# Expert weights W1 read as 4 MB transfers into neighbouring slots of the weight ring

**Profiler page.** How to read it: one execution, slowest core, us unless ns; L and a number is a source line. 1 busy time by engine, 2 the same in 40 slices (tenths; PEclk the granted TensorE clock), 3 DMA queues, 4 the chain that set the end, 5 groups by cost and what they waited for, 6 DMA issues and landing times.

```text
span 1200.4 us, 13953 instructions
## 1 busy us (share of the span) xinstructions
PE 1149.3 (96%) x5620; PEld 541.5 (45%) x5620; DVE 319.2 (27%) x659; ACT 267.2 (22%) x371; POOL 208.3 (17%) x67
## 2 busy tenths in 40 slices
PE   9999999999999999999999999999999999999996
PEld 9888898987333333333333333333333333332321
DVE  2862255024211222122212211222122211222112
ACT  6654445452000111110110101111101101010001
POOL 6976898740000000000000000000000000000000
PEclk9999999999999999999999999999999999999998
DMA  9854765739999999999999999999999999999995
GB/s 337 280 166 173 263 245 185 255 140 397 423 430 427 427 427 429 429 429 429 428 428 429 429 428 429 428 429 429 429 428 429 429 428 428 429 429 428 429 426 244
DMA packets 55625, 453.16 MB, mean 378 GB/s; under 512 B 7014, under 2 KB 7596, under 8 KB 30252
## 3 DMA queue, kind: packets, MB, share of 16 engines
q1 hardware_dynamic: 55232, 452.20, 91.4%
q10 hardware_dynamic: 364, 0.54, 0.1%
HBM read 451.68 MB, written 1.05 MB: 377 GB/s over the span
## 4 chain that ended last, share of the span: by engine, by line
PE 80%; DMA 8%; DVE 5%; SPq 2%; issue 2%; ACT 2%; DVEq 0%; another core or an unknown queue 0%; POOL 0%; POOLq 0%
PE ps L1916 29%; PE ps L1962 17%; PE ps L1467 13%; DMA late<-in_w_e 8%; PE ps L1511 4%; PE ps L1881 3%; PE ps L1812 2%; SPq L414 2%; PE ps L1946 2%; PE ps L1679 2%; DVE middle L1365 2%; DVE middle L1374 2%; PE ps L1896 2%; ACT middle L863 1%; DVE middle L1382 1%
## 5 line engine op out<-in xcount | busy, mean ns | idle before, releaser
L1916 PE MATMUL ps<-late,middle 128*64 128x512 f32 x1024 | 227.6, 595 | 8.2 <-DMA late<-in_w_e 8.1
L551 POOL TENSOR_TENSOR pairs<-raw,pairs 128x2048 fp32r<-128x2048 f32 x42 | 197.3, 4711 | 62.4 <-ACT pairs L642 62.4
L591 POOL TENSOR_TENSOR normed<-normed,extra 128x512 f32<-128x512 f32 x1 | 1.3, 1266 | 925.4 <-ACT normed L900 925.4
L1916 PEld LDWEIGHTS ps<-late,middle 128*64 128x64 f32 x1024 | 71.2, 137 | 152.1 <-issue 134.5
L1467 PE MATMUL ps<-pairs,hT 128*128 128x512 f32 x576 | 133.6, 392 | 0.0
L863 ACT ACTIVATE middle<-middle 128x512 f32<-128x512 f32 x32 | 20.2, 631 | 467.6 <-DVE middle L1365 467.6
L1467 PEld LDWEIGHTS ps<-pairs,hT 128*128 128x128 f32 x576 | 107.5, 188 | 22.4 <-issue 0.5
L642 ACT ACTIVATE pairs<-raw 128x2048 fp32r<-128x2048 f32 x42 | 80.3, 1916 | 58.8 <-PE ps L1467 32.9
L1365 DVE TENSOR_SCALAR middle<-ps 128x512 f32<-128x512 f32 x32 | 22.2, 692 | 251.9 <-PE ps L1916 251.9
L1266 DVE TENSOR_TENSOR middle<-ps,g_ffn 128x512 f32<-128x512 f32 x32 | 22.1, 692 | 175.3 <-PE ps L1854 174.3
L1812 PE MATMUL ps<-normed,middle 128*64 128x512 f32 x248 | 65.3, 605 | 0.0
(11 more groups left out here) (248 smaller groups left out, 1073.4 us busy)
## 6 DMA issues: line engine op xcount, KB each, us to landing
late<-in_w_e SPq DMA_DIRECT2D x79, 2048.0 KB, 35.6
raw<-in_w_e SPq DMA_DIRECT2D x31, 2048.0 KB, 35.0
free_slot<-in_w_e SPq DMA_DIRECT2D x15, 2048.0 KB, 34.6
last_slot<-in_w_e SPq DMA_DIRECT2D x15, 2048.0 KB, 34.4
extra<-in_w_e SPq DMA_DIRECT2D x15, 2048.0 KB, 35.9
shared<-in_w_e SPq DMA_DIRECT2D x15, 2048.0 KB, 35.7
after_rows<-in_w_e SPq DMA_DIRECT2D x14, 2048.0 KB, 35.7
raw<-in_w_in SPq DMA_DIRECT2D x18, 1024.0 KB, 5.9
```

What stands on the lines that cost most here:

```text
L551: g.tensor_tensor(low, raw_half(m), high, ALU.subtract).then_inc(s["low_made"], 1)
L1916: last = M.matmul(ps[64 * j:64 * j + 64, HIDDEN_BANKS[h], :], xeT[:, c % 2 * W1_SUB + part, j0:j0 + SLOTS], w[:, h * D + j * HALF:h * D + ...
```

**Timings so far.**

| what | value |
|---|---|
| median of 3 runs | 1200.1 us (1200.08 to 1200.7) |
| the profiled execution | 1202.21 us, its span 1200.4 us |
| TensorE matmul busy | 1149.3 us, 96% of the span |
| VectorE, ScalarE, GpSimd busy | 319.2, 267.2, 208.3 us |
| moved by DMA | 453.16 MB in 55625 packets, mean 378 GB/s |
| main hardware queue | 91.4% of 16 DMA engines' span |
| median time from issue to landing of a 2 MB chunk | 34.4 to 35.9 us |
| granted TensorE clock | 0.996 of full speed |

**Computes.**

```python
    def expert_block(args):
        xblk, e = args
        hcat = xblk @ w1[e] + b1[e]                      # w1[e] is 1024 x 2048: 8.39 MB
        glu = jnp.minimum(hcat[:, :D_FF_EXPERT], SWIGLU_LIMIT)
        lin = jnp.clip(hcat[:, D_FF_EXPERT:], -SWIGLU_LIMIT, SWIGLU_LIMIT)
        act = (lin + 1.0) * glu * jax.nn.sigmoid(SWIGLU_ALPHA * glu)
        return act @ w2[e] + b2[e]                       # w2[e] is 1024 x 1024: 4.19 MB
```

**Patch.** From the fifth expert on, two neighbouring chunks of W1 are one transfer of 4 MB with 32 KB (four rows) for each partition, into two slots that lie side by side. It is issued once both slots have been used, and TensorE waits once, before the first of the two chunks. The last two W1 chunks of the very last expert stay single. The first four experts keep single 2 MB transfers; their W1 chunk is a 16 KB half of each 32 KB run. Buffers are laid out so that slots 0 and 1, 2 and 3, 6 and 7, 8 and 9 are neighbours, the slots' order and the order of the first loads are changed to suit, and the rows of the tokens and the gain are arranged in groups of four. Three semaphores are merged into others, with the same waits.

```diff
-        chunk_slots = ([free_slot[:], last_slot[:], extra[:], late_slot(memT_slot), raw_slot(1), shared[:], raw_slot(0)]
-                       + [late_slot(q) for q in pair_order] + [late_slot(hT_slot), after_rows[:]])
+        chunk_slots = ([last_slot, free_slot, extra, shared, raw_slot(0), raw_slot(1)] + [late_slot(q) for q in pair_order]
+                       + [late_slot(hT_slot), late_slot(memT_slot), after_rows[:]])
+        wide_slots = {0: last_slots[:], 2: extra_and_shared[:], 6: late[:, 0:2 * CHUNK], 8: late[:, 2 * CHUNK:4 * CHUNK]}
...
+            def wide_source(k, e):
+                rows_ = a["w_e1"][0, e, k // 2 * HALF:(k // 2 + 1) * HALF, :]
+                return rows_.rearrange("(p i) n -> p (i n)", i=2 * W1_SUB)
+
+            def load_wide(c, e):
+
+                slot = slot_of(c, False)
+                sp.dma_start(wide_slots[slot], wide_source(c % CHUNKS, e)).then_inc(chunk_full[slot], 16)
+
             def chunk_source(c, e):
 
                 k = c % CHUNKS
                 if k < W1_CHUNKS:
-                    rows_ = a["w_e1"][0, e, k * W1_SUB * P:(k + 1) * W1_SUB * P, :]
-                    return rows_.rearrange("(p i) n -> p (i n)", i=W1_SUB)
+                    return wide_source(k, e)[:, k % 2 * CHUNK:(k % 2 + 1) * CHUNK]
...
                     before = FIRST_CHUNKS + m - N_CHUNK_SLOTS
+                    wide = c < W1_CHUNKS and not (is_last and c >= 2)
+                    if wide and c % 2 == 0:
+                        continue
                     chunk_was_used(i * UNROLL + before // CHUNKS, before % CHUNKS)
-                    if is_last and m in LAST_CUT:
+                    if wide:
+                        load_wide(m - 1, e)
+                    elif is_last and m in LAST_CUT:
                         load_cut_chunk(m, e)
...
             def first_gather(t, blocks=range(4)):
                 for q in blocks:
                     for j in range(2):
-                        first = j * HALF + q // W1_SUB * W1_SUB * P + q % W1_SUB
+                        first = j * HALF + q
                         last = M.matmul(ps[:, GATHER_BANK, q * P + j * SLOTS:q * P + (j + 1) * SLOTS],
-                                        normed[:, t, first:first + W1_SUB * (P - 1) + 1:W1_SUB], take[:, t, :],
+                                        normed[:, t, first:first + 4 * (P - 1) + 1:4], take[:, t, :],
...
-            def chunk_arrived(i, c, step_is_first):
-
+            def chunk_arrived(i, c, step_is_first, is_last=False):
+
+                k = c % CHUNKS
+                if not step_is_first and k < W1_CHUNKS and k % 2:
+                    if is_last and k == W1_CHUNKS - 1:
+                        slot = slot_of(c, False)
+                        loads = FIRST_CHUNKS // N_CHUNK_SLOTS + 1 + sum(h % N_CHUNK_SLOTS == slot for h in HALVED_LOADS)
+                        pe.wait_ge(chunk_full[slot], 16 * loads)
+                    return
```

More of the change, by code:

```diff
@@ L177, in layer_program @@
         after_rows = sb("after_rows", [P, CHUNK])
-        free_slot = sb("free_slot", [P, CHUNK])
         with ExitStack() as early:
@@ L196, in layer_program @@
         normed = sb("normed", [P, TT, D])
-        extra = sb("extra", [P, CHUNK])
+        extra_and_shared = sb("extra_and_shared", [P, 2 * CHUNK])
+        extra, shared = extra_and_shared[:, 0:CHUNK], extra_and_shared[:, CHUNK:2 * CHUNK]
         side = extra[:, 0:HALF_CHUNK].rearrange("p (t d) -> p t d", t=TT)
         sgu_vectors = extra[:, HALF_CHUNK:CHUNK]
-        shared = sb("shared", [P, CHUNK])
         with ExitStack() as early:
@@ L211, in layer_program @@
         middle = sb("middle", [P, MIDDLE])
-        last_slot = sb("last_slot", [P, CHUNK])
+        last_slots = sb("last_slots", [P, 2 * CHUNK])
+        last_slot, free_slot = last_slots[:, 0:CHUNK], last_slots[:, CHUNK:2 * CHUNK]
         ident = sb("ident", [P, P])
@@ L310, in layer_program @@
             consts_made diag_made x1_ss x2_ss f_ss wsgu_masked x_sq x_std x_rstd mem_sq
-            mem_std mem_rstd mem_normed z_abs z_exp z_ln logs_made cum_made cum_exp cum_neg_exp cum_diff
+            mem_std mem_rstd mem_normed z_abs z_exp z_ln logs_made cum_made cum_exp cum_diff
             rest_exp keys_made r_sig r_gate sv_stat sv_mv sv_std sv_rstd sv_g sv_normed o_sq o_ss o_std o_rstd
@@ L317, in layer_program @@
             rows_high rows_made slot_gate_made actT_filled actT_made y_filled y_high y_low sums_made sums_begun chunk_used b1_high b1_split f_sq f_std f_rstd
-            last_part0 last_part1 f_stat f_mean f_made wr_scaled first_take0 gate_filled gated f_made_too f_scaled x2_normed_too""".split()
+            last_part0 last_part1 f_stat f_made wr_scaled first_take0 gate_filled gated f_made_too f_scaled x2_normed_too""".split()
         s = {n: sem(n) for n in names}
@@ L350, in layer_program @@
         hT_slot, memT_slot = N_PAIR_SLOTS, N_PAIR_SLOTS + 1
-        chunk_slots = ([free_slot[:], last_slot[:], extra[:], late_slot(memT_slot), raw_slot(1), shared[:], raw_slot(0)]
-                       + [late_slot(q) for q in pair_order] + [late_slot(hT_slot), after_rows[:]])
+        assert pair_order == list(range(N_PAIR_SLOTS)) and hT_slot == N_PAIR_SLOTS
+        chunk_slots = ([last_slot, free_slot, extra, shared, raw_slot(0), raw_slot(1)] + [late_slot(q) for q in pair_order]
+                       + [late_slot(hT_slot), late_slot(memT_slot), after_rows[:]])
+        wide_slots = {0: last_slots[:], 2: extra_and_shared[:], 6: late[:, 0:2 * CHUNK], 8: late[:, 2 * CHUNK:4 * CHUNK]}
         assert len(chunk_slots) == N_CHUNK_SLOTS and 2 * PIECE_HALF == CHUNK == 2 * DC * T
@@ L453, in _ @@
                 if n == 2 * PIECES.index("ga0"):
-                    load_chunk(0, 0, True)
+                    load_chunk(1, 0, True)
                 if n == 2 * PIECES.index("xv0"):
@@ L459, in _ @@
                     filled(sp, "vm11")
-                    load_chunk(3, 0, True)
+                    load_chunk(10, 1, True)
                 load_half(n)
@@ L468, in _ @@
                                      cols).then_inc(s["b1_in"], 16)
-                    load_chunk(1, 0, True)
+                    load_chunk(0, 0, True)
                 if n == 2 * PIECES.index("xv1"):
@@ L473, in _ @@
                     sp.wait_ge(s["r_gate"], 2)
-                    sp.dma_start(g_ffn[:].rearrange("p (b i) -> p b i", i=W1_SUB),
-                                 a["norm_ffn_g"][0].rearrange("(b p i) -> p b i", b=4, i=W1_SUB)).then_inc(s["gffn_in"], 16)
+                    sp.dma_start(g_ffn[:].rearrange("p (b i) -> p b i", i=2 * W1_SUB),
+                                 a["norm_ffn_g"][0].rearrange("(b p i) -> p b i", b=2, i=2 * W1_SUB)).then_inc(s["gffn_in"], 16)
                     for q in range(4):
@@ L479, in _ @@
             sp.wait_ge(s["low_made"], HALVES - 2)
+            load_chunk(5, 0, True)
+            filled(sp, "ao3")
+            load_chunk(3, 0, True)
+            sp.wait_ge(s["low_made"], HALVES)
             load_chunk(4, 0, True)
-            filled(sp, "ao3")
-            load_chunk(5, 0, True)
-            sp.wait_ge(s["low_made"], HALVES)
+            filled(sp, "x210")
             load_chunk(6, 1, True)
-            filled(sp, "x210")
+            sp.wait_ge(s["first_half_used"], len(PIECES))
             load_chunk(7, 1, True)
-            sp.wait_ge(s["first_half_used"], len(PIECES))
+            filled(sp, "x211")
             load_chunk(8, 1, True)
-            filled(sp, "x211")
             load_chunk(9, 1, True)
-            load_chunk(10, 1, True)
             sp.wait_ge(s["x2_normed"], 2)
@@ L696, in _ @@
             A.activation(ec, cum, ACT.Exp, scale=1.0 / TAU).then_inc(s["cum_exp"], 1)
-            A.activation(z, cum, ACT.Exp, scale=-1.0 / TAU).then_inc(s["cum_neg_exp"], 1)
+            A.activation(z, cum, ACT.Exp, scale=-1.0 / TAU).then_inc(s["cum_exp"], 1)
             high_parts("u", 0)
@@ L854, in copy_gathered @@
                 sc.wait_ge(s["gather_filled"], need)
-                by_part = gathered.rearrange("s (b i p) -> s b p i", b=W1_CHUNKS // 2, i=W1_SUB)
-                in_rows = ps[:, GATHER_BANK, :].rearrange("s (b p i) -> s b p i", b=W1_CHUNKS // 2, i=W1_SUB)
+                by_part = gathered.rearrange("s (i p) -> s p i", i=2 * W1_SUB)
+                in_rows = ps[:, GATHER_BANK, :].rearrange("s (p i) -> s p i", i=2 * W1_SUB)
                 A.activation(by_part, in_rows, ACT.Copy).then_inc(s["gather_copied"], 1)
@@ L1018, in _ @@
             filled(ve, "k")
-            ve.wait_ge(s["cum_neg_exp"], 1)
+            ve.wait_ge(s["cum_exp"], 2)
             ve.wait_ge(s["consts_made"], 1)
@@ L1409, in out_moments @@
                 ve.wait_ge(s["f_stat"], 2)
-                V.bn_aggr(mean, moments).then_inc(s["f_mean"], 1)
-                ve.wait_ge(s["f_mean"], 1)
+                V.bn_aggr(mean, moments).then_inc(s["f_stat"], 1)
+                ve.wait_ge(s["f_stat"], 3)
```

(2 more changed lines are left out.)

**Effect.** The kernel needs nearly the same time, 0.25% more.

The changed kernel took 1203.36 us (median of 8 runs, 1202.81 to 1205.84), the kernel before 1200.09 us (8 runs, 1200.03 to 1202.19). The ratio is 1.0025 with a 95% interval of 1.0016 to 1.0033, so the change costs 1.9 to 4.0 us. The stretches are therefore compared one by one.

The account below looks back on a forecast made before the run. The prediction took the DMA weight stream to bound the kernel in the experts, not TensorE. Its sum was 1200.1 - 3 (long transfers) + 4 (coarser wait at the end), about 1201.0 us, with a range of 1196.5 to 1203.5.

Parts of the forecast that it names:

- Within 0.2%: Whole kernel: the outcome that the changed kernel's time stays within 0.2% of the time before; chance 0.47.
- slower: Whole kernel: the outcome that the change makes it slower, beyond the band of 0.2%; chance 0.23.
- The start: First loads of the kernel: reordered, they move the same bytes; no cost was entered in the sum.
- the DMA engines set the pace: In the experts: DMA share 1.01 at 428 GB/s in every stretch; TensorE would bound some 7 to 9 us under today's time.
- The long transfers: 55 wide W1 loads, 231 MB or 538 us of stream: doubled runs save 0.4 to 0.8%, 2 to 4 us.
- 5 ns or more: DMA engines: estimated fixed cost of one packet, beside 612 ns for a 16 KB run on one engine.
- The coarse wait: Last expert: its first two W1 chunks land together, 4.9 us before the third, so the end loses some 4 us.
- The forecast's way to 1193 us: End of the kernel: if long runs lift the stream by over 1.5%, TensorE's lead never runs out and it bounds the end.

**Why the prediction was close and its sum was not.**

The forecast was 1201.0 us, 0.9 us over the time before; the kernel took 1203.36 us, 3.3 us over it. The range of 1196.5 to 1203.5 held it, barely, and by luck in part: no term of the sum stood for the cost that came. "Within 0.2%" had been the likeliest case, at 0.47, and "slower" had 0.23; the measured +0.25%, with an interval of 0.16 to 0.33%, lies across the line between the two.

- **The main cause of the slowdown was not in the sum.** It is the first expert's gather of token rows, which the new weight layout makes read every fourth float32 column as TensorE's stationary operand. Each of its 32 weight loads takes 329 ns in place of 197, the first expert starts 3.64 us later (297.89 against 294.25 us), and its slots are reloaded as much later. Put alone into the kernel before, this gather costs 0.30% (0.20 to 0.40%), 3.6 us; taken out of the changed kernel, it turns 1.0025 into 0.999 (0.9981 to 0.9998) of the time before. The forecast had quoted this line in the diff and gave it no price: it said of the start only that the reordered first loads move the same bytes. The bytes were the same, but the time of their issue was not. The start, put at nothing without a reason, was the step that failed.
- **A delay on TensorE became a delay of the stream.** At 297 to 309 us the DMA engines ran short of queued transfers and moved 319 GB/s in place of 418. From 400 us to 1170 us their share is 1.00 or 1.01, so the gap is never made good, though TensorE itself has a lead for the next 600 us: between 300 and 900 us it never waited for a weight transfer. The forecast that the DMA engines set the pace was right; it was not followed back to the moment when that pace begins.
- **The long transfers, forecast at 2 to 4 us, saved 3.7 us.** The stream runs at 430 in place of 428 GB/s from 340 to 1140 us, by these rounded rates 0.47% of 800 us, 3.7 us. The kernel before, made to wait for two chunks at a time but with its 2 MB transfers, took 1.0021 of the time before; the changed kernel with the old gather, which has that wait and the 4 MB transfers, 0.999. The 55 long transfers have 7040 runs fewer, on 16 engines, so 3.7 us are some 8 ns for a run (an estimate), where the forecast had put 5 ns or more. The Trainium skill, "DMA: Bandwidth & Descriptors", section "Where 436 GB/s comes from", gives 435.2 GB/s as the limit of the ports into SBUF; the trace agrees in so far as no slice of 30 us in the changed kernel is above 434, and by that limit there was little left to win over 428.
- **The coarse wait, forecast at 4 us, cost 2.5 us** (0.12 to 0.29%; 3.2 us by the medians) when TensorE was made to wait for two W1 chunks at a time in the kernel before. The chain shows the mechanism as it was put: from the landing of the last expert's second W1 chunk to the half of the product that VectorE takes first there are 14.1 us in place of 10.5.
- **The forecast's way to 1193 us, a stream faster by over 1.5% with TensorE as the limit, did not occur.** The stream gained 0.47%.

The terms, +3.6 for the gather, +2.5 for the coarse wait and -3.7 for the long transfers, add up to +2.4 us, where 0.25%, 3.0 us, was measured; the difference lies within the intervals. The last two terms share a run, the kernel before with the coarse wait, which drops out of the sum: what the sum tests is that the gather costs as much in the kernel before as in the changed one. That the gather costs 3.6 to 4 us while the stretch from 297 to 309 us accounts for 2.8 us of lost stream in one profile is seen in part. Two other executions with that gather had a fall of the granted clock to 0.50 as well: in the kernel before with the new gather alone the first expert's first slot was reloaded at 300.31 us, 4.15 us later than in the kernel before, and the stretch lost 4.1 us at 273 GB/s; in the changed kernel with 2 MB transfers it was reloaded at 302.63 us, 6.47 us later, and the stretch lost (418 - 246) x 12 / 428 = 4.8 us at 246 GB/s. How often the clock falls in the timed runs was not recorded by stretch, so that share stays open.

**What to carry to other kernels.**

When a kernel is bound by a stream of transfers, find the moment at which the stream becomes continuous: a microsecond that any engine loses there, by holding the first buffers longer, is paid in full at the end, while one lost in the middle, where the consumer has a lead, may be free (not tried here). When a weight layout is changed for longer transfers, price every access that mirrors it on the other operand; here a stride of 16 bytes on 32 weight loads cost 3.6 us, as much as 231 MB in 4 MB transfers had saved (3.7 us). Larger transfers are also larger waits, and they are paid where the last consumer has no later work to catch up in, here with 2.5 us.

**What the runs showed of the hardware.**

A float32 weight load of 128x128 took 188 to 193 ns with neighbouring columns (the kernel before, lines 1786 and 1800), in the median 196 to 197 ns with its columns 8 bytes apart, and 329 ns with 16 bytes. The Trainium skill, "SBUF — State Buffer", section "Specifications (TRN2)", speaks of 16-byte lines of which a reader needs at least two hits each for full bandwidth. The trace agrees: two columns to a line were loaded in 197 ns, and one column to a line in 329. A wider stride was not run.

After those slow loads the granted clock of TensorE fell in two of the three profiles that have them: to 0.50 (1.2 of 2.4 GHz) at 290 to 292 us in the kernel before with the new gather, and to 0.50 at 292 to 294 and again at 298 to 300 us in the changed kernel with 2 MB transfers. TensorE was not idle ahead of it; it was loading weights and multiplying. In the three profiles with the old gather the clock stayed at 1.00 from 285 to 309 us. So few profiles do not show that the slow loads cause the fall. The windows of the changed kernel with 2 MB transfers:

```profile
288.00:290.00 2.00, 2.00 (x13) 2.00 (x12) 1.40 (x7) 1.65 (x6) 0.00 (x0) 1.00 1.05 446
290.00:292.00 2.00, 2.00 (x5) 0.95 (x5) 0.01 (x1) 1.05 (x1) 0.00 (x0) 0.72 0.96 410
292.00:294.00 2.00, 2.00 (x5) 1.09 (x4) 0.47 (x4) 0.00 (x0) 0.00 (x0) 0.50 1.01 434
298.00:300.00 2.00, 2.00 (x7) 1.39 (x6) 1.44 (x5) 0.00 (x0) 0.00 (x0) 0.50 0.67 274
```

Here the busy columns of PE are full while the number of matmuls falls to 5 in 2 us, at 290 and at 292 us, where the changed kernel at a clock of 1.00 has 7 and 10: a busy engine at half its clock.

The clock also fell in the last expert, in the three profiles with the old gather: the product with W2 there took 8.57 us in the kernel before, and 8.81 us both in the changed kernel with the old gather and in the kernel before with the coarse wait. In the three profiles with the new gather it took 7.11, 7.12 and 7.14 us at a clock of 1.00. Such a fall costs 1.5 to 1.7 us, about half of an effect looked for here, so the spans of single profiles do not settle it. Why it fell in those three is open.
